# One encoder block on eight cores: modulation products, gate logarithm and partition sums in a new order

### What is the reference?

```python
mod = silu(c) @ w_ada + b_ada                         # 2048 -> 6 x 2048
sh1, sc1, gt1, sh2, sc2, gt2 = split(mod, 6)
h = rmsnorm(x, g_norm1) * (1 + sc1) + sh1
proj = h @ w_in                                       # q, k, v, o, 16 gates, attention q, k, v
gates = proj[gate columns] + b_gates                  # li, lf_pre of both directions
lf = log_sigmoid(lf_pre)                              # decay of the mLSTM
m_out = sigmoid(mo) * head_layernorm(mlstm_forward + mlstm_backward) * g_mlstm_out
a_out = rmsnorm(windowed_gqa(rope(aq), rope(ak), av, sink), g_attn_out)
x = x + gt1 * (concat(m_out, a_out) @ w_out)          # the first residual
h = rmsnorm(x, g_norm2) * (1 + sc2) + sh2
x = x + gt2 * ((silu(h @ w_gate) * (h @ w_up)) @ w_down)
out = rmsnorm(x, g_final)
```

### What was edited?

- PE: the sums of quarter q+1 (`quarter_sums`) go ahead of the gate matmuls of quarter q. The rotation `rq` with the sums of the second modulation group, and the key scores, go one projection group later.
- ACT: sigmoid and logarithm of the gates go ahead of the 16 modulations of `hw` instead of behind them.
- DVE: more `ada` calls early (two ahead of quarter 3, three ahead of the angles, three instead of one at the wait for the logarithm), fewer later.
- The load of `xw` goes six modulation slots later, and GpSimd issues two more refills ahead of its work on it.
- The last three modulation slots are loaded between output and FFN weights, and consumed by DVE at weight slots 18 (two) and 19 (one), at the first residual.

```diff
-XW_AT = 32
+XW_AT = 38
...
+LATE_ADA = {18: 2, 19: 1}
+EARLY_ADA = N_ADA - sum(LATE_ADA.values())
+MIX = []
+for _z in range(NSPLIT):
+    MIX += [("split", _z)] + [("ada", EARLY_ADA + sum(c for z, c in LATE_ADA.items() if z < _z) + i)
+                              for i in range(LATE_ADA.get(_z, 0))]
...
+            for n in range(EARLY_ADA):
                 if n == XW_AT:
                     sp.dma_start(hw[:], a["xw"]).then_inc(xw_ld, 16)
                 if n >= ADAS:
                     sp.wait_ge(ada_acc, n - ADAS + 1)
...
+                ada_load(n)
+            for i, (kind, n) in enumerate(MIX):
+                was, o = MIX_HOLDS[i]
+                if was == "ada":
+                    sp.wait_ge(ada_acc, o + 1)
+                elif was == "proj":
+                    sp.wait_ge(w_used, o + 1)
                 else:
...
+                    sp.wait_ge(lo_ok, o + 1)
+                if kind == "ada":
+                    ada_load(n)
+                    continue
...
-            for s in range(4):
+            for s in range(6):
                 refill(s)
             pool.wait_ge(xw_ld, 16)
...
+            act.wait_ge(gin_ok, 1)
+            A(nlf0, nlf0, ACT.Sigmoid).then_inc(gsig_ok, 1)
+            act.wait_ge(gsig_ok, 1)
+            A(nlf0, nlf0, ACT.Ln).then_inc(gln_ok, 1)
             act.wait_ge(xw_ok, 4)
             act.wait_ge(mq_ok, QUARTERS)
             for kt in range(KT):
                 A(hw[:, kt, :], hw[:, kt, :], ACT.Identity, scale=mod[:, 1, kt:kt + 1], bias=mod[:, 0, kt:kt + 1])\
                     .then_inc(hw_ok, 1)
-
-            act.wait_ge(gin_ok, 1)
-            A(nlf0, nlf0, ACT.Sigmoid).then_inc(gsig_ok, 1)
-            act.wait_ge(gsig_ok, 1)
-            A(nlf0, nlf0, ACT.Ln).then_inc(gln_ok, 1)
...
             for q in range(QUARTERS):
-                ada((q + 1) * KT // 2 + (2 if q < QUARTERS - 1 else 0) - step[0])
+                ada((q + 1) * KT // 2 + 2 - step[0])
                 quarter(q)
-                if q == 3:
-                    angles()
-
+            ada(3)
+            angles()
             ada(5)
...
-            ada(1)
+            ada(3)
             dve.wait_ge(gln_ok, 1)
...
-            ada(11)
+            ada(8)
             keys_conv(0)
-            ada(1)
+            ada(2)
             keys_conv(1)
...
             keys_conv(3)
-            ada(3)
             dve.wait_ge(conv_ok, 8)
...
+            ada(5)
             dve.wait_ge(maskm_ld, 16)
...
-            ada(5)
+            ada(3)
             own = slice(WINDOW, WINDOW + OWN)
...
             modulation(1)
-            ada(3)
+            ada(2)
...
-            ada(5)
+            ada(3)
 
             def attn_max(p):
...
-            ada(6)
+            ada(5)
             dve.wait_ge(r_sb, 1)
...
-                if kt >= 3:
+                if kt in (3, 4, 5, 6, 7, 8, 9, 10, 11, 12, 13):
                     ada(1)
-                if kt >= 13:
-                    ada(1)
...
-                if z < 11:
-                    ada(1)
+                if z < KT + 2:
+                    ada(LATE_ADA.get(z, 0))
...
+            ada(LATE_ADA.get(KT + 2, 0))
...
             weights_lo(KT + 3)
+            ada(LATE_ADA.get(KT + 3, 0))
...
-            for q in range(QUARTERS):
+            def quarter_sums(q):
                 b = use("mq%d" % q)
...
+            quarter_sums(0)
+            for q in range(QUARTERS):
                 pe.wait_ge(hT_ok, KQ * (q + 1))
...
+                if q < QUARTERS - 1:
+                    quarter_sums(q + 1)
                 for kt in range(KQ * q, KQ * q + KQ):
                     last = pe.matmul(ps[6][0:GATES, :], wg[:, kt, :], hT[:, kt, :], start=(kt == 0), stop=(kt == KT - 1))
...
-                if g == 1:
+                if g == 2:
                     pe.wait_ge(aqt_sb, 1)
                     b = use("rq")
...
-                if g == 1:
+                if g == 2:
                     for h in range(HEADS):
                         key_scores(h)
```

More of the change, by code:

```diff
@@ L92 @@
 RAWS, ADAS, PARTS = 4, 4, 4
-XW_AT = 32
+XW_AT = 38
 FIRST_AFTER = [3, 4, 11, 12]
-FF_ORDER = [RAWS + n % ADAS for n in range(N_ADA - ADAS, N_ADA)] + [s % RAWS for s in range(NPROJ - RAWS, NPROJ)]
-BUF = [s % RAWS for s in range(NPROJ)] + [FF_ORDER[z % (RAWS + ADAS)] for z in range(NSPLIT)]
+LATE_ADA = {18: 2, 19: 1}
[4 more added lines that the diff above has]
+                              for i in range(LATE_ADA.get(_z, 0))]
+MIX_BUFS = [RAWS + n % ADAS for n in range(EARLY_ADA - ADAS, EARLY_ADA)] + [s % RAWS for s in range(NPROJ - RAWS, NPROJ)]
+MIX_HOLDS = [("ada", n) for n in range(EARLY_ADA - ADAS, EARLY_ADA)] + [("proj", s) for s in range(NPROJ - RAWS, NPROJ)] + MIX
+ABUF = [RAWS + n % ADAS for n in range(EARLY_ADA)] + [MIX_BUFS[MIX.index(("ada", n)) % len(MIX_BUFS)]
+                                                      for n in range(EARLY_ADA, N_ADA)]
+BUF = [s % RAWS for s in range(NPROJ)] + [MIX_BUFS[MIX.index(("split", z)) % len(MIX_BUFS)] for z in range(NSPLIT)]
 BUF_USES = [BUF[(s >= NPROJ) * NPROJ:s + 1].count(BUF[s]) for s in range(len(BUF))]
@@ L270, in program @@
         p_ld = [sem(f"p_ld{i}") for i in range(RAWS)]
-        ada_ld = [sem(f"ada_ld{i}") for i in range(ADAS)]
+        ada_ld = [sem(f"ada_ld{i}") for i in range(RAWS + ADAS)]
         x_ld = [sem(f"x_ld{i}") for i in range(TB)]
@@ L347, in _, with ada_load @@
                 sp.dma_start(xn[:, tb, :], a["x"][tb * P:(tb + 1) * P, :]).then_inc(x_ld[tb], 16)
-            for n in range(N_ADA):
+            def ada_load(n):
+                g, k = ADA_STEPS[n - ADA1] if n >= ADA1 else (0, 0)
+                dst, done = wbuf[ABUF[n]], ada_ld[ABUF[n]]
+                if k < KT:
+                    row = n if n < ADA1 else ADA1 + g * KT + k
+                    sp.dma_start(dst[:], a["w_ada"][row]).then_inc(done, 16)
+                else:
+                    sp.dma_start(dst[0:1, :], a["b_gate"][g - 2:g - 1, :]).then_inc(done, 16)
+            for n in range(EARLY_ADA):
                 if n == XW_AT:
@@ L352, in _ @@
                     sp.wait_ge(ada_acc, n - ADAS + 1)
[L353 to L357, removed]
-                else:
[L359 to L373, removed]
+                ada_load(n)
[5 more added lines that the diff above has]
+                    sp.wait_ge(w_used, o + 1)
+                else:
+                    sp.wait_ge(lo_ok, o + 1)
+                if kind == "ada":
+                    ada_load(n)
+                    continue
+                dst, src, done = wbuf[BUF[NPROJ + n]], a["w_split"][n], w_ld[BUF[NPROJ + n]]
+                if n == NSPLIT - 1:
+                    for c in range(4):
+                        part = slice(c * CH, (c + 1) * CH)
+                        sp.dma_start(dst[:, part], src[:, part]).then_inc(end_ld[c], 16)
                     break
-                sp.dma_start(wbuf[BUF[s]][:], src).then_inc(w_ld[BUF[s]], 16)
+                sp.dma_start(dst[:], src).then_inc(done, 16)
             for i in range(2, 4):
@@ L425, in _ @@
                 pool.tensor_tensor(part, part, rsw[:].unsqueeze(1).broadcast_to([P, 4, WIN]), ALU.mult).then_inc(xw_ok, 1)
-            for s in range(4, NK + 2):
+            for s in range(6, NK + 2):
                 refill(s)
@@ L733, in ada @@
                 for n in range(step[0], min(step[0] + count, N_ADA)):
-                    src = araw[n % ADAS]
-                    dve.wait_ge(ada_ld[n % ADAS], 16 * (n // ADAS + 1))
+                    src = wbuf[ABUF[n]]
+                    dve.wait_ge(ada_ld[ABUF[n]], 16 * ABUF[:n + 1].count(ABUF[n]))
                     if n < ADA1:
@@ L987, in _ @@
                     attn_prob(kt - PAIRS)
-                if kt >= 3:
+                if kt in (3, 4, 5, 6, 7, 8, 9, 10, 11, 12, 13):
                     ada(1)
-                if kt >= 13:
-                    ada(1)
+            ada(0)
             dve.wait_ge(*full("assq"))
@@ L1022, in head_centre @@
                 V.tensor_scalar(hm[:, part], hm[:, part], hsum[:, c], None, ALU.subtract).then_inc(hc_ok, 1)
-            ada(1)
+            ada(0)
             head_centre(0)
+            ada(0)
+            head_centre(1)
+            ada(0)
+            head_centre(2)
             weights_lo(0)
-            head_centre(1)
+            ada(0)
+            head_centre(3)
             weights_lo(1)
-            ada(1)
-            head_centre(2)
             weights_lo(2)
-            ada(1)
-            head_centre(3)
             dve.wait_ge(hsq_ok, HEADS)
@@ L1066, in mean_square @@
                 V.tensor_scalar(rs1[c, i:i + 1], rs1[c, i:i + 1], 1.0 / D, EPS, ALU.mult, ALU.add).then_inc(xms_ok, 1)
-            assert step[0] == N_ADA, step
             mean_square(0)
             weights_lo(KT + 3)
+            ada(LATE_ADA.get(KT + 3, 0))
             for i in range(2):
@@ L1107, in final_gain @@
```

(1 more changed line is left out.)

### What does the profiler show before the change?

One profiled execution on the slowest core, in us unless ns is written; L12 is line 12 of the kernel. 1 busy time (PEld: TensorE's weight loads), 2 busy tenths in 40 slices (PEclk: granted clock), 3 DMA queues, 4 the chain that ended last, 5 costly groups with the idle time before them and its releaser, 6 DMA issues.

```text
span 1009.9 us, 9228 instructions; the slowest of 8 cores (980.4 to 1009.9 us)
## 1 busy us (share of the span) xinstructions
PE 787.3 (78%) x2910; PEld 495.0 (49%) x2910; DVE 694.9 (69%) x625; ACT 401.8 (40%) x392; POOL 61.7 (6%) x77
## 2 busy tenths in 40 slices
PE   1458987999999896878687948978677676777777
PEld 1333343346555463456455626656454454555553
DVE  1585775447869084768856947968777777777776
ACT  5400001230100101123135848757666666666663
POOL 1000004008001001000000000000000000000000
PEclk9859987988878789798889979999999999999899
DMA  8999997959998979997999997999999999999992
GB/s 281 303 335 326 343 327 247 292 169 331 295 333 271 340 242 344 340 341 262 320 297 319 342 327 254 337 345 347 322 342 344 325 344 342 344 330 342 343 330 61
DMA packets 44595, 312.57 MB, mean 310 GB/s; under 512 B 4994, under 2 KB 5634, under 8 KB 7810
## 3 DMA queue, kind: packets, MB, share of 16 engines
q1 hardware_dynamic: 36452, 262.96, 77.7%
q0 software_dynamic: 6624, 46.14, 13.9%
q10 hardware_dynamic: 1472, 2.89, 1.2%
HBM read 311.45 MB, written 0.52 MB: 309 GB/s over the span
## 4 chain that ended last, share of the span: by engine, by line
DMA 38%; PE 35%; DVE 14%; issue 7%; ACT 6%; DVEq 0%; ACTq 0%; POOL 0%; SPq 0%; POOLq 0%
DMA raw<-w_split 24%; DMA araw<-w_ada 9%; PE ps L1242 8%; PE ps L1206 7%; DVE w_lo L1015 6%; PE ps L1227 5%; PE ps L1406 4%; ACT w_hi L608 4%; DMA raw<-w_proj 3%; PE ps L1260 2%; DVE acc L748 2%; DVE acc L761 1%; DMA widx<-widx 1%; PE ps L1256 1%; PE ps L1211 1%
## 5 line engine op out<-in xcount | busy, mean ns | idle before, releaser
L1406 PE MATMUL ps<-w_hi,cat 128*128 128x512 f32 x416 | 172.9, 416 | 72.7 <-DVE w_lo L1015 65.0
L1015 DVE TENSOR_TENSOR w_lo<-raw,w_hi 128x2048 fp32r<-128x2048 f32 x72 | 163.8, 2290 | 51.5 <-ACT w_hi L608 51.2
L1015 DVE TENSOR_TENSOR w_lo<-araw,w_hi 128x2048 fp32r<-128x2048 f32 x75 | 170.8, 2290 | 40.4 <-ACT w_hi L608 40.2
L761 DVE SCALAR_TENSOR_TENSOR acc<-araw,csil,acc 128x2048 f32<-128x2048 f32 x60 | 142.1, 2368 | 49.4 <-DMA araw<-w_ada 46.2
L1406 PE MATMUL ps<-w_lo,cat 128*128 128x512 f32 x416 | 165.6, 398 | 0.0
L608 ACT ACTIVATE w_hi<-araw 128x2048 fp32r<-128x2048 f32 x75 | 142.4, 1911 | 56.2 <-DMA araw<-w_split 54.3
L608 ACT ACTIVATE w_hi<-raw 128x2048 fp32r<-128x2048 f32 x72 | 136.9, 1911 | 65.0 <-DMA raw<-w_split 55.7
L1406 PEld LDWEIGHTS ps<-w_hi,cat 128*128 128x128 f32 x416 | 79.8, 192 | 118.1 <-issue 103.6
L1242 PE MATMUL ps<-raw,hw 128*64 128x256 f32 (+1 forms) x384 | 99.4, 424 | 13.6 <-DMA raw<-w_proj 13.6
L1206 PE MATMUL ps<-hT,raw 128*128 128x512 f32 x192 | 93.3, 650 | 19.8 <-DVE hT L814 19.8
L748 DVE SCALAR_TENSOR_TENSOR acc<-araw,csil,acc 128x1024 f32<-128x1024 f32 x60 | 77.0, 1284 | 31.3 <-DMA araw<-w_ada 27.0
(11 more groups left out here) (262 smaller groups left out, 741.8 us busy)
## 6 DMA issues: line engine op xcount, KB each, us to landing
araw<-w_ada SPq DMA_DIRECT2D x96, 1024.0 KB, 13.0
araw<-w_split SPq DMA_DIRECT2D x75, 1024.0 KB, 20.1
raw<-w_split SPq DMA_DIRECT2D x72, 1024.0 KB, 20.1
raw<-w_proj POOLq DMA_DIRECT2D x38, 1024.0 KB, 12.3
raw<-w_proj POOLq DMA_DIRECT2D x8, 768.0 KB, 12.2
xn<-x SPq DMA_DIRECT2D x4, 1024.0 KB, 13.0
hw<-xw SPq DMA_DIRECT2D x1, 2560.0 KB, 16.4
araw<-w_split SPq DMA_DIRECT2D x4, 256.0 KB, 17.2
```

Of the source, the lines that this page charges most:

```text
L761: V.scalar_tensor_tensor(out=dst[:], in0=src[:], scalar=csil[:, k:k + 1], in1=dst[:], op0=ALU.mult, op1=ALU.add).then_inc(ada_acc, 1)
L1015: V.tensor_tensor(w_lo[z % PARTS][:], wbuf[BUF[s]][:], w_hi[z % PARTS][:].bitcast(F32), ALU.subtract)\
L1406: last = pe.matmul(bk[:, 0:CH], stat, w[z % PARTS][:, part], start=(first and k == 0 and w is w_hi), stop=(last_ and k == len(lhs) - 1 and ...
```

### How long did it take before?

| | before |
|---|---|
| median of 3 runs | 1005.82 us (1002.87 to 1008.5) |
| the profiled execution | 1011.46 us |
| its span, slowest core (core 4) | 1009.9 us; the 8 cores 980.4 to 1009.9 us |
| PE / DVE / ACT busy | 787.3 (78%) / 694.9 (69%) / 401.8 us (40%) |
| chain that ended last | DMA 38%, PE 35%, DVE 14%, issue 7%, ACT 6% |
| moved by DMA | 312.57 MB, mean 310 GB/s |

### What happened to the run time?

Faster: a run takes 2.9% less time than it did.

The changed kernel takes 975.48 us (median of 4 runs, 972.98 to 977.81), the kernel before 1004.93 us beside it (median of 4 runs, 1002.87 to 1008.5). The ratio is 0.9712, with a 95% interval of 0.969 to 0.9734. The profiled execution took 976.16 us; its cores span 964.3 to 974.6 us, where those of before spanned 980.4 to 1009.9 us. Ratios leave out executions in which one die ended over 1% later than the other at a lower granted clock, or which took over 1.5% more than the fastest of their kernel.

The account below looks back on a forecast made before the run. The prediction took the kernel to be bound by its weight stream from about 645 us on, so only earlier gaps count. 12 + 2 + 3 = 17 us off 1005.8 gave 989 us, range 979 to 1001 us.

Parts of the forecast that it names:

- The bound: From about 645 us on, the weight stream binds at 343 GB/s; only fewer gaps before that bring the end sooner.
- The gap at 165 to 225 us: Largest stream gap, while DVE waits for turned gates and logarithm: 17.9 us lost, 12 us expected to be won.
- two thirds: Share of the 17.9 us stream loss at 165 to 225 us expected to be won, 12 us.
- The first residual: Stream at 252 GB/s for 20 us, a 5.3 us loss; three modulation slots there should win about 2 us.
- The gate matmuls: PE's gate matmuls leave the way from sums to hT; projections up to 10 us earlier, 3 us counted at the end.
- The load of xw "costs nothing": Loading xw later was to cost nothing, its modulated form being needed only behind the first key group.

Follow-up runs that it names:

- The changed kernel on the third chip: The changed kernel run again without an edit on a further chip, against the kernel before there (median 1006.69 us): ratio 0.9697 (0.9561 to 0.9833).

### Why the forecast of 989 us was too slow

**Main cause.** The kernel went from 1004.93 to 975.48 us, 29.5 us less where the forecast had 17. The main cause is that VectorE's (DVE's) modulation products were drawn ahead of the points at which DVE stood still for another engine, so that weight buffers kept coming free and the weight stream did not pause. With these products put back alone (and the load of `xw` with them), everything else of the change kept, the ratio to the kernel before was 0.9961 instead of 0.9712, and core 4's stream from 60 to 230 us fell to 289 GB/s, the rate of before. Against a kernel on the same chip that kept the products forward, at nearly the same clock in that stretch, the median of the eight cores' spans was 22.6 us longer. With the products drawn forward alone (and the load of `xw` and two refills with them), the stream ran at 327 GB/s against 331 with the whole change, and the median of the eight spans fell by 13.5 of the 22.2 us that the whole change brought on that chip.

**The bound.** The forecast took the kernel to be bound by its stream from 645 us on, so that only earlier gaps count. The traces bear this out: 339 and 341 GB/s from 640 to 940 us, and the bytes that core 4 moved sooner, worth some 39 us at the full rate, match the 37.3 us by which its span fell.

**The gap at 165 to 225 us, 12 us.** This term was mis-sized. The forecast put the loss in two windows of 20 us at 17.9 us and took two thirds of it. In those two windows 240 became 344 and 139 became 329 GB/s, which is (104 + 190) x 20 / 341 = 17.2 us, nearly all of it; over 60 to 230 us it was 21 us. The "two thirds" rested on no row. DVE had nothing else to do in its waits and slots were to be loaded, so the seven more products ran almost wholly in idle time: the waits for the turned gates and for the logarithm, 11.50 and 10.78 us, went to nothing. A third wait, which the forecast did not see, went too: 11.72 us for the sums of the last quarter, ending at 159.94 us. The logarithm's own move did little of it: with seven more products in front, DVE waited 1.9 to 4.4 us for the logarithm where it had stayed in its old place.

**The first residual, 2 us.** Right in kind and too small. With the three late slots put back, core 4 moved 302 instead of 322 GB/s over 60 us, which is 3.5 us; the mean over the cores gives 4.5 us against another kernel of the same chip. The ratio moved by 1.1 points, about 11 us, but two cores had a granted clock of 0.79 in that profile, and they alone ended at 994 us.

**The gate matmuls, 3 us.** The size was too low where PE's clock was low, and the path was missed. The forecast saw PE's projections come up to 10 us sooner; the first key group came 5.65 us sooner on core 4 (190.75 against 196.40 us). What counts more is that the sums come sooner to DVE. With the sums put back alone the ratio was 0.9849 instead of 0.9712, and 3.7 MB (11 us) less had moved by 230 us on core 4 than with only the logarithm put back, because DVE waited longer for the sums, 12.7 us for the last quarter's against 5.1 to 6.7 us, and freed no buffer meanwhile. This price goes with PE's clock: from 60 to 160 us, the cores moved 310 GB/s on average with late sums at a clock of 0.74 to 0.80, 333 to 335 with early sums on the same chip, and 334 and 335 with late sums at 0.87 to 0.91 on other chips. The parts overlap, too. Undone one by one they cost 2.5, 0.7, 1.4 and 1.1 points, 5.7 together, where the whole change brings 2.9; they share one chain, some of those points are clock, and they are read across two chips.

**The load of xw "costs nothing".** PE indeed did not wait for it: the first key group began at 190.75 us and ran on without a gap. But GpSimd's scaling of it now falls beside DVE's products. Three products took 14.43 us, 4.81 us each instead of 2.35, and in that window the stream ran at 289 GB/s (285 before), (341 - 289) x 20 / 341 = 3.0 us short of full rate. Moving the load alone was not tried.

**Left out altogether: the clock of single pairs of cores.** The metric is the slowest core. In the profile of before, four cores had a granted clock of 0.79 from 230 to 320 us, with PE busy 90.00 of 90 us, and their stream fell to 300 to 307 GB/s. On core 4, 15.5 of the 39 us of bytes moved sooner lie between 230 and 400 us, where its clock went from 0.82 to 0.94. The four cores went from 1005.4 to 968.7 us, the other four from 988.5 to 970.2 us. The 18 us of the latter are close to the 17 us of the forecast, but that is luck: the stretch from 60 to 230 us alone gave them 17 us (34 GB/s more on average), and the forecast took its sum from a time that the other four set. Inside single executions such cores end some 10 us later or more: with the logarithm put back, 976.6 to 986.5 us at clock 0.78 beside 967.1 to 976.0 us at 0.94 to 0.98. No run sets the clock by itself, so this goes together and is not shown as cause. Whether the change makes such stretches rarer is open. They fell on different pairs in different executions, the changed kernel's too, where cores 0 and 1 once took 987.4 and 980.0 us. Its four executions of the first comparison show none, but too few were seen to tell order from luck.

### What carries over to other kernels?

Where an engine that frees the buffers of a saturated stream waits for a result of another engine, put work that frees a buffer ahead of that wait: it runs in the idle time, and can win the whole gap. Look for every wait of that engine in the stretch, also one that another engine's order makes longer when its clock is low (here the late sums), and price each part by the megabytes moved by a given moment, which add up where times of overlapping parts do not. With several cores, read the same window on all of them before you subtract from the slowest one: here four of eight carried a second cost in another stretch than the gap.

### What did the runs show of the hardware?

**DVE's products and GpSimd's scaling slow each other.** These are GpSimd's four products of `hw` by `rsw` on core 4, first in the kernel before (start, length, instruction, idle before it, releaser):

```profile
153.65 11.40 POOL L425 TENSOR_TENSOR hw<-hw,rsw 128x1280 f32<-128x1280 f32 x4 [29.44 <-DMA hw<-xw]
```

and then in the changed kernel:

```profile
179.47 17.58 POOL L440 TENSOR_TENSOR hw<-hw,rsw 128x1280 f32<-128x1280 f32 x4 [23.21 <-DMA hw<-xw]
```

Before, none of DVE's products ran beside them, and they took 11.40 us. After, they ran beside DVE's products and took 17.58 us, and three of those products took 14.43 instead of some 7.1 us. The other profiles of core 4 agree. Where the two did not meet, GpSimd took 11.78 us (products put back) and 12.01 us (sums put back), and DVE's next products 2.43 and 2.44 us each; where they met, in the four others, GpSimd took 17.58 to 18.33 us. The changed kernel on the third chip has the pair 17.58 and 13.86 us. The Trainium skill, SBUF — State Buffer (Who interferes with whom), states that a DVE instruction with two SBUF inputs contends with a GpSimd instruction that reads SBUF; the products have two such inputs, and the trace agrees.
